# A two-block transformer kernel: in what order a matmul walks its moving columns

## The diff under test

Three helpers give a view of an operand with its columns in another order, and `order_of` picks one by the name of the phase: falling runs of 128 columns in up1 and down1, of 32 in up2 and down2, 4 columns from each half by turns in in2 and out2, and falling runs of 16 elsewhere (in1, out1). Moving operand and result of each matmul get the same view, so the same column of the result still comes from the same column of the operand. The stationary operand is as before. The token tiles of in1 and in2, and those of out1 that `tok_tile` computes, keep their order; so do the matmuls of attention and recurrence.

```diff
--- before.py
+++ after.py
@@ -1904,10 +1904,29 @@
 
         @block.tensor
         def _(pe):
-            def chunk(o, lhs, k, s, c, t, ends):
+            def falling_runs(ap, run):
+
+                return ap.rearrange("p (r c) -> p r c", c=run)[:, ::-1, :]
+
+            def by_halves(ap):
+
+                return ap.rearrange("p (h r c) -> p r h c", h=2, c=4)
+
+            def order_of(name):
+
+                if name.startswith("down1") or name.startswith("up1"):
+                    return lambda ap: falling_runs(ap, 128)
+                if name.startswith("down2") or name.startswith("up2"):
+                    return lambda ap: falling_runs(ap, 32)
+                if name == "out2" or name == "in2":
+                    return by_halves
+                return lambda ap: falling_runs(ap, 16)
+
+            def chunk(o, lhs, k, s, c, t, ends, name):
 
                 h, l = whi[:, s, c * NW:(c + 1) * NW], wlo[:, s, c * NW:(c + 1) * NW]
                 ah, al = lhs[:, k, t * P:(t + 1) * P], lhs[:, k, S + t * P:S + (t + 1) * P]
+                o, h, l = (order_of(name)(ap) for ap in (o, h, l))
                 nc.tensor.matmul(o, ah, h, start=k == 0, stop=False)
                 nc.tensor.matmul(o, ah, l, start=False, stop=False)
                 return nc.tensor.matmul(o, al, h, start=False, stop=ends and c == TC - 1)
@@ -1920,7 +1939,7 @@
                         if t == 0:
                             pe.wait_ge(ev("lo_done"), base + (j + 1 + STAGES))
                         for c in range(TC):
-                            last = chunk(PS[:, LAST_BANK[name] + t, :], lhs, TC * j + c, (base + j) % SPLITS, c, t, j == T - 1)
+                            last = chunk(PS[:, LAST_BANK[name] + t, :], lhs, TC * j + c, (base + j) % SPLITS, c, t, j == T - 1, name)
                         if t == 1:
                             last.then_inc(ev("tile_used"), 1)
                     if t == 0:
@@ -1981,7 +2000,7 @@
                         pe.wait_ge(ev("lo_done"), base + (j + 1 + STAGES))
                         for c in range(TC):
                             for t in range(TT):
-                                last = chunk(PS[:, 4 * g.turned + 2 * bank + t, 0:wd], lhs, TC * j + c, s, c, t, j == T - 1)
+                                last = chunk(PS[:, 4 * g.turned + 2 * bank + t, 0:wd], lhs, TC * j + c, s, c, t, j == T - 1, name)
                         last.then_inc(ev("tile_used"), 1)
                     if ends:
                         held_tiles(name, lhs, base)
@@ -2021,11 +2040,11 @@
                             for f in range(2):
                                 o = PS[:, 4 * (s ^ g.turned) + 2 * (j // (FT // 2)) + f, :]
                                 at = slice(c * FW + f * P, c * FW + (f + 1) * P)
-                                nc.tensor.matmul(o, whi[:, j % SPLITS, at], actu[:, k, :], start=k == 0, stop=False)
+                                nc.tensor.matmul(order_of(name)(o), whi[:, j % SPLITS, at], order_of(name)(actu[:, k, :]), start=k == 0, stop=False)
                             for f in range(2):
                                 o = PS[:, 4 * (s ^ g.turned) + 2 * (j // (FT // 2)) + f, :]
                                 at = slice(c * FW + f * P, c * FW + (f + 1) * P)
-                                last = nc.tensor.matmul(o[:, S:2 * S], wlo[:, j % SPLITS, at], actu[:, k, 0:S],
+                                last = nc.tensor.matmul(order_of(name)(o[:, S:2 * S]), wlo[:, j % SPLITS, at], order_of(name)(actu[:, k, 0:S]),
                                                         start=False, stop=k == KC - 1)
                         last.then_inc(ev("tile_used"), 1)
                 if turned is not None:
@@ -2094,10 +2113,11 @@
                         at_k = FC * j + c
                         for f in range(2):
                             o, at = PS[:, bank + f, :], slice(c * FW + f * P, c * FW + (f + 1) * P)
-                            nc.tensor.matmul(o, whi[:, s, at], act1[:, at_k, :], start=at_k == 0, stop=False)
+                            nc.tensor.matmul(order_of("in1")(o), whi[:, s, at], order_of("in1")(act1[:, at_k, :]), start=at_k == 0, stop=False)
                         for f in range(2):
                             o, at = PS[:, bank + f, :], slice(c * FW + f * P, c * FW + (f + 1) * P)
-                            last = nc.tensor.matmul(o[:, S:2 * S], wlo[:, s, at], act1[:, at_k, 0:S], start=False, stop=at_k == KC - 1)
+                            last = nc.tensor.matmul(order_of("in1")(o[:, S:2 * S]), wlo[:, s, at], order_of("in1")(act1[:, at_k, 0:S]), start=False,
+                                                    stop=at_k == KC - 1)
                 else:
                     last = tok_tile(bank, s, wd, TC * j)
                 last.then_inc(ev("tile_used"), 1)
@@ -2365,10 +2385,11 @@
                         at_k = FC * j + c
                         for f in range(2):
                             o, at = PS[:, banks[f], :], slice(c * FW + f * P, c * FW + (f + 1) * P)
-                            nc.tensor.matmul(o, whi[:, s, at], act2[:, at_k, :], start=at_k == 0, stop=False)
+                            nc.tensor.matmul(order_of("in2")(o), whi[:, s, at], order_of("in2")(act2[:, at_k, :]), start=at_k == 0, stop=False)
                         for f in range(2):
                             o, at = PS[:, banks[f], :], slice(c * FW + f * P, c * FW + (f + 1) * P)
-                            last = nc.tensor.matmul(o[:, S:2 * S], wlo[:, s, at], act2[:, at_k, 0:S], start=False, stop=at_k == KC - 1)
+                            last = nc.tensor.matmul(order_of("in2")(o[:, S:2 * S]), wlo[:, s, at], order_of("in2")(act2[:, at_k, 0:S]), start=False,
+                                                    stop=at_k == KC - 1)
                 else:
                     for t in range(TT):
                         if t == 1 and j == 0 and k >= 14:
```

## The computation

```python
# block 1
proj = rms_norm(x, pre_mix_norm[l]) @ w_in[l]          # 2048 -> 5656
...                                                    # differential and sparse attention
x = x + rms_norm(mix @ w_out[l], post_mix_norm[l])     # 2048 -> 2048
u = causal_dwconv(rms_norm(x, pre_ffn_norm[l]) @ w_up[l], conv_w[l], conv_b[l])   # 2048 -> 11264
gate, up = jnp.split(u, 2, axis=-1)
x = x + rms_norm((gelu(gate) * up) @ w_down[l], post_ffn_norm[l])                 # 5632 -> 2048
# block 2
proj = rmsnorm(x, mix_pre_gain) @ w_in_2               # 2048 -> 5376
...                                                    # window attention and a chunked recurrence
x = x + rmsnorm(concat([attn, rnn]) @ w_out_2, mix_post_gain)
u = relu(rmsnorm(x, mlp_pre_gain) @ w_up_2)            # 2048 -> 8192
x = x + rmsnorm((u * u) @ w_down_2, mlp_post_gain)     # 8192 -> 2048
```

## Baseline

| what | before |
|---|---|
| time, median of 2 runs | 2239.21 us (2238.68 to 2239.74) |
| profiled execution, span | 2235.6 us |
| TensorE matmul busy (PE) | 2215.5 us, 99% |
| TensorE weight load busy (PEld) | 1891.4 us, 85% |
| VectorE busy (DVE) | 1416.2 us, 63% |
| ScalarE busy (ACT) | 1118.0 us, 50% |
| GpSimd busy (POOL) | 65.7 us, 3% |
| share of the chain that ended last | PE 95%, DVE 2%, DMA 1% |
| HBM | 414.85 MB read, 187 GB/s over the span |

### Profiler output for the unedited kernel

The page is one execution under the profiler, slowest core; times in us unless marked ns, Lnnn a source line. Parts: engine busy times, 40 slices in busy tenths (PEclk is TensorE's granted clock), DMA queues, the critical chain, the costliest instruction groups (busy, mean ns, idle before and its releaser), DMA issues.

```text
span 2235.6 us, 34152 instructions
## 1 busy us (share of the span) xinstructions
PE 2215.5 (99%) x12721; PEld 1891.4 (85%) x12721; DVE 1416.2 (63%) x1827; ACT 1118.0 (50%) x1567; POOL 65.7 (3%) x95
## 2 busy tenths in 40 slices
PE   8999999999999999999999999999999999999998
PEld 7888888888888888888888888888888888888887
DVE  6466685677776447777566786657666444666545
ACT  5454464555555445555454554545444444444443
POOL 5100000000000000000000000000000000000000
PEclk9999999999999999999999999999999999999999
DMA  9954455566566666666657455566666666666663
GB/s 291 317 180 133 132 167 181 162 190 205 178 201 195 190 194 189 187 188 200 209 147 206 142 162 160 180 195 167 196 191 193 191 196 190 191 192 188 214 192 112
DMA packets 321663, 418.84 MB, mean 187 GB/s; under 512 B 13566, under 2 KB 233048, under 8 KB 320788
## 3 DMA queue, kind: packets, MB, share of 16 engines
q1 hardware_dynamic: 316548, 398.81, 58.3%
q0 software_dynamic: 4720, 16.49, 2.5%
q10 hardware_dynamic: 288, 2.10, 0.3%
HBM read 414.85 MB, written 2.49 MB: 187 GB/s over the span
## 4 chain that ended last, share of the span: by engine, by line
PE 95%; DVE 2%; DMA 1%; issue 1%; ACT 1%; POOL 0%; POOLq 0%; DVEq 0%; SPq 0%; ACTq 0%
PE PS L2024 25%; PE PS L2028 13%; PE PS L1912 10%; PE PS L1911 10%; PE PS L1913 10%; PE PS L2097 5%; PE PS L2368 3%; PE PS L2100 2%; PE PS L2113 2%; PE PS L2115 2%; PE PS L2114 2%; PE PS L2371 2%; PE PS L2381 1%; PE PS L2383 1%; PE PS L2382 1%
## 5 line engine op out<-in xcount | busy, mean ns | idle before, releaser
L2024 PE MATMUL PS<-actu,whi 128*128 128x512 f32 x2432 | 755.6, 392 | 0.0
L2028 PEld LDWEIGHTS PS<-actu,wlo 128*128 128x128 f32 x2432 | 457.1, 188 | 99.9
L1226 DVE TENSOR_TENSOR wlo<-stage,whi 128x1024 fp32r<-128x1024 f32 x296 | 360.4, 1223 | 216.5 <-ACT whi L790 216.2
L1198 DVE TENSOR_TENSOR wlo<-stage,whi 128x1024 fp32r<-128x1024 f32 x245 | 298.9, 1225 | 301.2 <-ACT whi L732 301.2
L2028 PE MATMUL PS<-actu,wlo 128*128 128x256 f32 x2432 | 480.0, 279 | 0.0
L790 ACT ACTIVATE whi<-stage 128x1024 fp32r<-128x1024 f32 x296 | 311.4, 1057 | 304.9 <-PE PS L2028 291.6
L732 ACT ACTIVATE whi<-stage 128x1024 fp32r<-128x1024 f32 x245 | 258.7, 1060 | 344.6 <-PE PS L1913 321.4
L2024 PEld LDWEIGHTS PS<-actu,whi 128*128 128x128 f32 x2432 | 368.4, 188 | 0.6 <-issue 0.4
L1913 PE MATMUL PS<-whi,gT 128*128 128x512 f32 x864 | 336.4, 389 | 0.0
L1912 PE MATMUL PS<-wlo,gT 128*128 128x512 f32 x864 | 336.4, 389 | 0.0
L1911 PE MATMUL PS<-whi,gT 128*128 128x512 f32 x864 | 336.4, 389 | 0.0
(11 more groups left out here) (338 smaller groups left out, 2482.4 us busy)
## 6 DMA issues: line engine op xcount, KB each, us to landing
stage<-in_w_up SPq DMA_DIRECT2D x304, 512.0 KB, 3.9
stage<-in_w_down SPq DMA_DIRECT2D x216, 512.0 KB, 4.2
stage<-in_w_in SPq DMA_DIRECT2D x160, 512.0 KB, 3.8
stage<-in_w_out SPq DMA_DIRECT2D x64, 512.0 KB, 4.2
stage<-in_w_in SPq DMA_DIRECT2D x16, 256.0 KB, 4.0
DQK<-in_cmp_k_w POOLq DMA_DIRECT2D x8, 512.0 KB, 6.6
DQK<-in_cmp_v_w POOLq DMA_DIRECT2D x8, 512.0 KB, 6.3
stage<-in_w_in SPq DMA_DIRECT2D x8, 280.0 KB, 8.3
```

Of the source, the lines that this page charges most:

```text
L1198: nc.vector.tensor_tensor(wlo[:, s % SPLITS, 0:wd], stage[:, s % STAGES, 0:wd], whi[:, s % SPLITS, 0:wd].bitcast(F32), ALU.subtract).then_ ...
L1226: nc.vector.tensor_tensor(wlo[:, j % SPLITS, :], stage[:, j, :], whi[:, j % SPLITS, :].bitcast(F32), ALU.subtract).then_inc(ev("lo_done"), 1)
L2024: nc.tensor.matmul(o, whi[:, j % SPLITS, at], actu[:, k, :], start=k == 0, stop=False)
L2028: last = nc.tensor.matmul(o[:, S:2 * S], wlo[:, j % SPLITS, at], actu[:, k, 0:S], start=False, stop=k == KC - 1)
```

## On the chip

| | before | after |
|---|---|---|
| time, median of 2 runs | 2239.21 us | 2269.69 us (2269.37 to 2270.02) |
| span of the profiled execution | 2235.6 us | 2268.2 us |

What follows compares the result with a forecast made beforehand. TensorE was taken to bound the kernel everywhere, so only matmul pitch counts. Nothing removed and 0 to a few us added, 2239 us plus about 2, gave 2241 us, range 2230 to 2262.

Steps and rivals of the forecast that it cites:

- What bounds the kernel: Whole kernel: TensorE bounds it everywhere, idle 0.0 or 0.1 us before touched matmuls, clock 1.00; only matmul pitch counts.
- no matmul, load or byte is removed: All matmuls touched: the change removes no matmul, weight load or byte, only reorders columns; nothing removed from 2239 us.
- the address walk would come along free: Reordered matmuls: pitches of 0.69 us (four feature matmuls) and 0.226 us (token matmul) stay, no new wait.
- the sum: Whole kernel: nothing removed, 0 to a few us added, 2239 us plus about 2.
- a fixed toll of 12 ns per matmul: Feature and token phases: each matmul costs about 12 ns beyond one column per cycle, whether 256 or 512 columns.
- the conclusion drawn: Toll between matmuls: a gain must come from its 12 ns, but no row hints order moves it; 4% faster by over 2%.
- The rival: Jumps between about 211,000 runs: one 0.42 ns cycle each, 88 us, 2327 us; slower by over 2% got 10%.
- a chance of 86%: Whole kernel: chance given to the time staying within 2% of before.

## Afterwards

### Why the prediction was wrong

The main cause of the slowdown is that TensorE reads its moving operand from SBUF more slowly when a matmul's columns come in runs of 32 or fewer. With the new order on the read side alone the kernel took 2274.88 us; with it on the result side alone, 2238.49 us, against 2238.93 us unchanged. The largest part, 18.5 of 33.3 us between the traces, lies in the second mixer (in2 and out2), where 4 columns of each half of the operand are read by turns (halves of 4, below) and a matmul of 512 columns starts 250.0 ns after the one before it for 226.8 in out2, and 250.4 for 233.2 in in2; with that order alone undone the kernel took 2253.77 us. Next is down2, the last projection of the second block, where falling runs of 32 make each of 1,536 matmuls 6.6 ns longer, 10.2 us.

- What bounds the kernel: right. PE stays busy 99% of the span, the waits did not grow (19.0 us of the span without a matmul for 20.1 before), the granted clock stayed at 1.00, and so every nanosecond of pitch reached the end.
- That no matmul, load or byte is removed: right, 34,152 instructions in both pages.
- **The step that failed: the address walk would come along free and the pitches, the distances between the starts of matmuls, would stay, so that the sum adds about 2 us.** It was an assumption, since no row of before shows a matmul with a broken walk. It held for runs of 128, at 226.7 ns for a matmul of 512 columns, and failed for 32 (233.3 ns) and for halves of 4 (250.0 ns); between the traces it cost 33.3 us where the sum had 2. The time of 2269.69 us lies above the range's end of 2262 us.
- The split of the pitch into one column a cycle and a fixed toll of 12 ns per matmul, the same at 256 and 512 columns, fits only the mean of the feature matmuls before. Taken singly they have 115.8 ns at 256 columns, 9.1 ns above one column a cycle, and 229.2 ns at 512, 15.9 ns above. And the conclusion drawn, that nothing hints at the order of columns moving the toll, says only that no row tested it: every row before is of the old order.
- The rival, a bubble of one cycle at each of 211,000 jumps for 88 us, was right that the walk costs time and wrong on how. Falling runs of 4 make 128 runs in a matmul and cost 6.6 ns, the same as 16 runs of 32; 8 runs of 64 cost nothing. What the walk costs depends on run length and pattern, not on the count of jumps alone, and the growth came to a third of the rival's price. That the growth of 1.4% still lies within the 2% that got a chance of 86% is luck and no support for a free walk; the range stopped short of the ground between no cost and the rival's.

The Trainium skill bears on this twice. SBUF — State Buffer, in "Door 1: The DMA port swizzle", says that consecutive accesses to one 16-byte line of SBUF run at full bandwidth, that each crossing to a new line pays a penalty, and that this makes 4 float32 values free. A run of 4 float32 columns that starts on a line fills it, and a broken order of such runs crosses to a new line as often as the rising one. By that rule even the halves at 4 would cost nothing more; the trace disagrees, with 250.0 for 226.8 ns, and here the bound lay between runs of 128 and 256 bytes. The same section gives PSUM lines of 8 bytes and says that a non-contiguous PSUM access slows matmuls significantly. The run with the result alone reordered, in runs down to 4 float32 values, shows no such slowing: 226.8 ns in out2 and 2238.49 us in all against 2238.93 us unchanged.

What stays open is how the read path arrives at these steps. No single one of these sets the cost: not the count of jumps (above); not the number of dimensions, as halves by turns in runs of 64 took 226.7 ns; not a backward direction, as a rising walk that skips every other run of 16 took 241.5 ns; not the distance of the jump, as the halves in runs of 64 jump by over 100 columns for nothing and falling runs of 4 by 7 columns for 6.6 ns. A rule that joins several of them is not ruled out. That runs of 32 to 4 cost a token matmul the same in falling order but more and more by halves was measured and not explained, nor why runs of 16 with gaps cost more (241.5 ns) than runs of 4 with gaps (232.6 ns), nor the uneven cost of feature matmuls in falling runs (the last point below).

### What to carry to other kernels

Where TensorE bounds a kernel, the order in which a matmul walks its moving operand is part of its cost even if every element is read once: keep runs of at least 64 float32 columns, the shortest that was free in all four walks tried (falling, halves by turns, neighbouring runs swapped, rising with gaps), and measure one phase before going shorter. If a result has to be in a broken order, put the break on the result side, which was free here down to runs of 4. And read an effect like this by the pitch of single phases: the page's token lines went from a mean of 389 to 393 ns, which mixes down1 (no change) with down2 (6.6 ns), and the matmuls of out2, with 23 ns more each, stand in no line of the page, as their groups are too small.

### What the runs showed of the hardware

- For a token matmul (512 columns of weights move), with a pitch of 226.7 ns in rising order, falling runs cost a step and then nothing more: 0 ns at runs of 64, 128 and 256, 6.6 ns at 32, 16, 8 and 4.
- With runs read from the two halves by turns it is a ladder of 0, 0, 10.0, 13.3, 16.6 and 23.3 ns for runs of 128, 64, 32, 16, 8 and 4, each within 0.1 ns of a multiple of 3.33 ns, eight cycles at 2.4 GHz.
- At falling runs of 32 two matmuls that follow each other take 237.5 and 229.2 ns by turns in down2a (starts at 1799.82, 1800.05 and 1800.29 us in the trace), whichever operand they read; before, both took 227 ns.
- Feature matmuls (activations move), which read activations that lie still while token matmuls read freshly written weights, show the same: by halves of 4 in in2 250.4 ns for 233.2 at 512 columns and 126.6 for 115.5 at 256. Falling runs of 32 cost them less than a token matmul (230.8 for 229.2 ns at 512, nothing at 256), runs of 16 cost more (236.0 ns at 512, 120.6 for 115.8 at 256), and so the flat step of the token matmuls is not a rule for them.
